# Two jobs of an output projection interleaved, both key groups turned by one transpose, and three LayerNorm statistics issued later

## The chip, the cores and the metric

The kernel runs on one core of a Trainium2 chip. The metric is the device time of one execution in microseconds (us), as the median of three runs. Five engines work side by side and meet only at semaphores: TensorE (PE, matrix products; PEld is its weight load), VectorE (DVE), ScalarE (ACT), GpSimd (POOL) and SyncE (SP), which issues loads. Each engine takes its instructions in the order written, and an instruction that waits holds all that stand behind it on its engine.

## The reference

Two layers of a backbone over 1024 latent tokens and 256 context tokens, width 1024. What matters here, per layer `l`:

```python
k_l = rope(rms_norm(heads(p_lat[1], 2), k_gain[l]))          # 2 key heads of 64, 1280 tokens with the context
o_lat = blocked_attention(q_l, k_all, v_all)                 # 8 query heads, 4 to a key head
merged = sigmoid(g_a) * br_a + sigmoid(g_b) * br_b + sigmoid(g_c) * br_c
out_lat = merged @ w_out[l]                                  # 1024 x 1024
h_lat = layer_norm(alpha * h_lat + gate[:, None, :] * out_lat, post_ln_g[l], post_ln_b[l])
```

The input projection gives queries, keys, values, gates and the inputs of two convolutional branches from one modulated stream `u`. The last layer needs the latent tokens alone, but keys and values of all 1280.

## The kernel before

**Layout and jobs.** Activations lie with features on the 128 partitions and tokens along the columns; 1024 features are 8 tiles (`KD`). A job gives one output tile of 128 features: over 8 slices `k` of the input features, three products (weights high times input high, weights low times high, high times low) are added up in PSUM, each in chunks of at most 512 columns. High and low parts are a float32 number split in two. `products` issues one slice, `job` all of them. Jobs alternate between two PSUM slots; `mm[par]` counts jobs done, `sfree[par]` slots read, `wsplit[par]` halves of weight tiles that GpSimd has split (`split`, L656 the copy to high, L658 the difference to low). SyncE loads a weight tile (`load`) once the tile two before it has been split. For most output jobs of layer 1 the split weights have buffers of their own (`okh`, `okl`).

**Keys.** The first six jobs of a layer are K, Q0, Q1, Q2, Q3 and V; all take 1280 columns in layer 0, and K and V alone do in layer 1. ScalarE evacuates a job's slot to `fc` (`evac`), and TensorE turns it to token order in pieces of up to four 128x128 transposes (`turn_piece`, L823), between the slices of a later job (`tokens_inside`, `keys_inside`). VectorE applies norm and rotation (`normed`). For keys, `k_out` (L1598) writes the result twice into `kd`, so that each key head stands in two copies side by side, and TensorE turns each key head in three pieces, six in all, one in front of each of slices 1 to 6 of the fourth job (`keys_inside`, `to_keys`). ScalarE writes the high part of a piece into `kT` over 128 partitions (`k_hi`, L1182), and VectorE overwrites partitions 64 to 127 with the low part (`k_lo`, L1612). Pieces and statistics alternate between two PSUM banks; a piece waits until the piece two before it has been read.

**Merge and output projection.** 24 jobs of 4 slices give the three branches; VectorE multiplies them with their gates and adds. The last of them yields, per output tile `j`, a merged tile whose high part ScalarE writes (`merged_hi`, into `Mh`) and whose low part VectorE writes (`merged_lo`, L1839, into `Ml`), counted by `s_mg`. The output projection then runs over two column groups: group 0 is 512 columns wide, group 1 the other 768 (512 in layer 1), 8 jobs each. Its first job waits for `s_mg` in front of each slice. ScalarE scales a finished job into `e` (`scaled`, L1409), VectorE adds the residual and the running sum (`z_sum`, L1889 to L1896; L1898 is its count of a finished sum). SyncE issues the residual's loads, and the weight load behind each, once `z_sum` has gone far enough.

**Statistics.** The LayerNorm's mean and variance are products with a matrix of equal entries (`stat`, L829) over a sum that VectorE has made. Those of group 0 are issued inside jobs of group 1 (`sums_inside`): the mean in front of slice 3 of its first job, the variance in front of slice 1 of its third (fourth in layer 1). Behind a mean, ScalarE copies it and VectorE subtracts and adds the squares (`deviations`, L1904, L1804; L1910 counts them); behind a variance come ScalarE's root (L1342), VectorE's reciprocal (L1795), the product (L1915) and the next layer's stream `Uh`, `Ul` (`next_u`).

**Early gate chunks.** Between the layers TensorE computes eight gate chunks of layer 1 (`gate_matmul`, L920), 24 products of 512 columns each, from the first column group of the new stream. GpSimd splits a chunk's weights once the chunk two before is done, and a chunk also waits until ScalarE has read the chunk two before it (`early_gate`, L1450). In layer 0 the mean of group 1 stands inside chunk 0 behind 12 products, its variance behind chunk 3. Then the first two jobs of layer 1 run their first 512 columns (`job_begun`), once chunk 6 has been read, and after that their other columns (`job_ended`).

## Time and profile before

| | |
|---|---|
| Median of three runs | 2679.32 us (2678.72 to 2680.15) |
| The profiled execution's own time | 2684.73 us |
| Its span, first to last instruction | 2682.9 us |
| TensorE, busy time | 2622.7 us (98%) |
| VectorE, busy time | 1726.5 us (64%) |
| Mean granted clock of TensorE | 0.992 |

The span is cut into instructions with a start and a duration; a bracket behind a row tells how long its engine stood idle before it and which engine, tile and line released it. Durations of matmuls overlap, so a stretch is measured from start to start. The granted clock is given as a share of 2.4 GHz.

### The profile page before, as it was taken

To read this page: it belongs to the slowest core of one execution; us is meant where nothing else is said; L and a number is where in the kernel's file an instruction comes from. 1 tells how busy PE (TensorE), PEld (TensorE's weight loads), DVE (VectorE), ACT (ScalarE), POOL (GpSimd) and SP (SyncE) were. 2 spreads that over 40 slices of the span, in tenths; PEclk is the share of its full clock that TensorE was granted. 3 is DMA by queue.
4 is the path that set the end of the run, shared out by engine and by line. 5 is a ranking of instruction groups with operands and counts; after the bars stand their busy time and mean duration, and the time that the engine had idled before them with its cause. 6 is when DMAs were issued, how large, how long until landed. Compare 5 with 4: busy or idle time off the path is not lost.

```text
span 2682.9 us, 32363 instructions
## 1 busy us (share of the span) xinstructions
PE 2622.7 (98%) x13218; PEld 2157.5 (80%) x13218; DVE 1726.5 (64%) x1788; ACT 845.5 (32%) x1220; POOL 1003.1 (37%) x883
## 2 busy tenths in 40 slices
PE   7999999999999999999999999999999999999997
PEld 4888888888887888888878778888888888887875
DVE  3756566655129988846657765777773399866755
ACT  3234444444200000034314433555552000006324
POOL 3632121211243333334575763212124455554550
PEclk8999999999999999999999999999999999999998
DMA  6011111111264011124333512110112211114432
GB/s 270 32 65 50 40 50 40 50 44 50 83 212 186 32 40 40 36 89 157 129 121 138 180 40 75 36 44 36 40 49 78 79 48 48 47 59 139 140 110 86
DMA packets 74595, 220.48 MB, mean 82 GB/s; under 512 B 8400, under 2 KB 11728, under 8 KB 73424
## 3 DMA queue, kind: packets, MB, share of 16 engines
q1 hardware_dynamic: 51984, 178.03, 19.4%
q10 hardware_dynamic: 22464, 40.38, 4.0%
q8 instruction: 105, 1.72, 0.3%
q14 instruction: 42, 0.34, 0.0%
HBM read 173.29 MB, written 45.09 MB: 81 GB/s over the span
## 4 chain that ended last, share of the span: by engine, by line
PE 90%; DVE 6%; ACT 1%; issue 1%; DMA 1%; POOL 0%; SPq 0%; ACTq 0%; DVEq 0%; POOLq 0%
PE PS L768 50%; PE PS L920 21%; PE PS L956 6%; PE PS L978 6%; PE PS L965 5%; DVE cv L1731 1%; DMA wmA<-wmod 1%; PE PS L829 1%; PE PS L942 1%; DVE e L1795 1%; PE PS L823 1%; DVE e L1804 1%; DVE kd L1598 0%; PE PS L844 0%; PE PS L1117 0%
## 5 line engine op out<-in xcount | busy, mean ns | idle before, releaser
L656 POOL CAST wh<-wraw 128x512 fp32r<-128x512 f32 (+1 forms) x394 | 321.7, 817 | 1211.6 <-PE PS L768 587.6
L658 POOL TENSOR_TENSOR wl<-wraw,wh 128x512 fp32r<-128x512 f32 (+1 forms) x394 | 570.4, 1448 | 31.5
L1731 DVE SCALAR_TENSOR_TENSOR cv<-hc,vec,cv 128x1024 f32<-128x1024 f32 x360 | 435.7, 1237 | 8.8
L768 PE MATMUL PS<-Uh,wh 128*128 128x512 f32 (+1 forms) x1536 | 429.1, 375 | 7.4 <-ACT Uh L1146 5.8
L768 PE MATMUL PS<-Uh,wl 128*128 128x512 f32 (+1 forms) x1536 | 422.6, 371 | 0.0
L768 PE MATMUL PS<-Ul,wh 128*128 128x512 f32 (+1 forms) x1536 | 421.2, 370 | 0.0
L1697 DVE TENSOR_TENSOR PTl<-PS,PTh 128x512 fp32r<-128x512 f32 x328 | 226.8, 691 | 280.0 <-ACT PTh L1261 279.4
L920 PE MATMUL PS<-Uh,wh 128*128 128x512 f32 (+1 forms) x960 | 358.0, 373 | 2.2 <-POOL wl L658 2.2
L920 PE MATMUL PS<-Uh,wl 128*128 128x512 f32 (+1 forms) x960 | 357.4, 372 | 0.0
L920 PE MATMUL PS<-Ul,wh 128*128 128x512 f32 (+1 forms) x960 | 357.2, 372 | 0.0
L1261 ACT ACTIVATE PTh<-PS 128x512 fp32r<-128x512 f32 x328 | 196.2, 598 | 447.7 <-PE PS L965 447.0
L768 PEld LDWEIGHTS PS<-Uh,wh 128*128 128x128 f32 x1536 | 266.7, 189 | 65.1 <-issue 11.2
L768 PEld LDWEIGHTS PS<-Uh,wl 128*128 128x128 f32 x1536 | 267.5, 189 | 53.5
L768 PEld LDWEIGHTS PS<-Ul,wh 128*128 128x128 f32 x1536 | 266.8, 188 | 53.6
L1659 DVE TENSOR_REDUCE nm<-PS 128x1 f32<-128x1280 f32 (+1 forms) x144 | 195.7, 1364 | 36.3 <-PE PS L956 36.2
L920 PEld LDWEIGHTS PS<-Uh,wh 128*128 128x128 f32 x960 | 180.8, 188 | 37.9 <-POOL wl L658 3.6
L920 PEld LDWEIGHTS PS<-Ul,wh 128*128 128x128 f32 x960 | 180.7, 188 | 34.3
L920 PEld LDWEIGHTS PS<-Uh,wl 128*128 128x128 f32 x960 | 180.7, 188 | 34.0
L965 PE MATMUL PS<-ident,Pr 128*128 128x128 f32 x1312 | 197.2, 273 | 0.1
L965 PEld LDWEIGHTS PS<-ident,Pr 128*128 128x128 f32 x1312 | 161.0, 141 | 43.3 <-DVE qTl L1651 5.3
L1238 ACT ACTIVATE Pr<-PS,nm 128x1280 f32<-128x1280 f32 (+1 forms) x144 | 177.2, 1232 | 18.5 <-DVE nm L1659 18.5
L956 PE MATMUL PS<-kT,qTh 128*128 128x512 f32 (+1 forms) x400 | 150.9, 378 | 2.7 <-DVE qTl L1651 1.9
(164 smaller groups left out, 3538.7 us busy)
## 6 DMA issues: line engine op xcount, KB each, us to landing
wraw<-w SPq DMA_DIRECT2D x156, 512.0 KB, 3.4
graw<-stg ACTq DMA_DIRECT2D x88, 256.0 KB, 2.0
wmB<-wmod SPq DMA_DIRECT2D x32, 512.0 KB, 7.0
e<-graw SPq DMA_DIRECT2D x24, 640.0 KB, 4.0
wraw<-w SPq DMA_DIRECT2D x48, 256.0 KB, 4.1
e<-graw SPq DMA_DIRECT2D x24, 512.0 KB, 3.6
wmA<-wmod SPq DMA_DIRECT2D x8, 1024.0 KB, 12.1
hL<-hT_in SPq DMA_DIRECT2D x8, 640.0 KB, 22.0
```

What stands on the lines that cost most here:

```text
L656: nc.gpsimd.tensor_copy(hi[:, s], wraw[par][:, s]).then_inc(whi[par], 1)
L658: nc.gpsimd.tensor_tensor(lo[:, s], wraw[par][:, s], hi[:, s].bitcast(F32), ALU.subtract).then_inc(wsplit[par], 1)
L768: ins = mmul(PS[:, at + c:at + c + m], w[:, k * P:(k + 1) * P], x[:, k, c0 + c:c0 + c + m], start=(first and a == 0), stop=(last and a == 2))
L920: ins = mmul(PS[:, FB[x % 2]:FB[x % 2] + m], w[n % 2][:, k * P:(k + 1) * P], u[:, k, c:c + m], start=(r == 0), stop=(r == 23))
L956: ins = mmul(PS[:, s0 + c:s0 + c + m], x[un % 2][:, h * P:(h + 1) * P], kT[:, g, k0 * P + c:k0 * P + c + m], start=(a == 0), stop=(a == 1))
L965: ins = nc.tensor.transpose(PS[:, PT0[bank] + h * P:PT0[bank] + (h + 1) * P], Pr[:, un % 2, h, kt * P:(kt + 1) * P], ident[:])
L978: ins = mmul(PS[:, O0:O0 + 512], Vt[:, k0 + kt, g, :], x[b][:], start=(kt == 0 and a == 0), stop=(kt == nk - 1 and a == 1))
L1238: fn(Pr[:, g, h, :nk * P], PS[:, s0:s0 + nk * P], ACT.Exp, bias=nm[:, m:m + 1], accum_out=rs[:, g, h:h + 1]).then_inc(s_exp, 1)
L1261: fn(PTh[(sb + step) % 3][:], PS[:, PT0[bank]:PT0[bank] + 512], ACT.Copy).then_inc(pt_hi[bank], 1)
L1659: nc.vector.reduce_max(nm[:, m:m + 1], PS[:, s0:s0 + nk * P], AX_X, negate=True).then_inc(s_nm, 1)
L1697: tt(PTl[b][:], PS[:, PT0[bank]:PT0[bank] + 512], PTh[b][:].bitcast(F32), ALU.subtract).then_inc(pt_free[bank], 1)
L1731: ins = stt(cv[:, i, c0:c0 + n], hc[:, i, CPAD * who + c0 + tap:CPAD * who + c0 + tap + n], vec[:, l, wt:wt + 1], cv[:, i, c0:c0 + n], ALU ...
```

## The change

It has three parts.

1. In the output projection's column group 0, the first two jobs are issued in one interleaved order: slices 0 to 5 of the first, 0 and 1 of the second, 6 of the first, 2 and 3 of the second, 7 of the first, 4 to 7 of the second. Each slice waits for its own `s_mg` and, at slices 0 and 4, for its half of the weights.
2. `k_out` writes the roped keys once. The three pieces that are turned, in front of slices 2, 3 and 5 of the fourth job, hold both key heads, one in partitions 0 to 63 and the other in 64 to 127. ScalarE copies each half into partitions 0 to 63 of that head's part of `kT`, VectorE writes each low part to partitions 64 to 127.
3. In layer 0, the variance of column group 0 is issued in front of slice 4 of the third job of group 1, not slice 1; the mean of group 1 behind 20 products of gate chunk 0, not 12; the variance of group 1 behind 8 products of gate chunk 4, not at the end of chunk 3.

```diff
--- before.py
+++ after.py
@@ -60,10 +60,10 @@
 NV = V_BM + 3 * KD
 
 
-O_K, O_Q0, O_KT0, O_KT1, O_Q1, O_Q2, O_Q3, O_V = range(8)
+O_K, O_Q0, O_KT, O_Q1, O_Q2, O_Q3, O_V = range(7)
 QKV_OPS = (O_K, O_Q0, O_Q1, O_Q2, O_Q3, O_V)
-O_CMEAN, O_CVAR, N_OPS = 8, 9, 14
-O_OMEAN, O_OVAR = (10, 12), (11, 13)
+O_CMEAN, O_CVAR, N_OPS = 7, 8, 13
+O_OMEAN, O_OVAR = (9, 11), (10, 12)
 
 
 
@@ -89,7 +89,7 @@
 
 
 def op_width(l, op):
-    return TALL if l == 0 or op in (O_K, O_V, O_KT0, O_KT1) else LAT
+    return TALL if l == 0 or op in (O_K, O_V, O_KT) else LAT
 
 
 def group(l, g):
@@ -355,7 +355,7 @@
 
 
         e = [at(f"e{i}", [P, EW], F32, rE + i * EW * 4) for i in range(6)]
-        kd = at("kd", [P, NTOK, NKV, 2, HD], F32, rE + 2 * EW * 4)
+        kd = at("kd", [P, TALL], F32, rE + 2 * EW * 4)
         stg = [at(f"stg{i}", [P, 512], F32, rE + i * 2048) for i in range(2)]
         qd = [at(f"qd{i}", [P, 4, 2, HD], F32, rE + 4096 + i * 2048) for i in range(2)]
         qTh = [at(f"qTh{i}", [P, 512], F32R, rE + 8192 + i * 2048) for i in range(2)]
@@ -461,7 +461,7 @@
         s_sq = sem("squares")
         s_ms = sem("mean_square")
         s_rstd = sem("rstd")
-        s_kd = sem("k_duplicated")
+        s_kd = sem("k_roped")
         s_vhi = sem("v_hi")
         s_khi = sem("k_hi")
         s_kv = sem("kv_ready")
@@ -869,9 +869,9 @@
                     pe.wait_ge(s_fc, 6 * l + n + 1)
                     turn_piece(l, op, i, lambda t: fc[n % 2][:, t * P:(t + 1) * P])
 
-                def to_keys(g, i):
+                def to_keys(i):
                     pe.wait_ge(s_kd, l + 1)
-                    turn_piece(l, O_KT0 + g, i, lambda t: kd[:, t, g].rearrange("p a d -> p (a d)"))
+                    turn_piece(l, O_KT, i, lambda t: kd[:, t * P:(t + 1) * P])
 
                 def tokens_inside(op, ks):
                     def hook(k):
@@ -880,10 +880,8 @@
                     return hook
 
                 def keys_inside(k):
-                    if 1 <= k < 4:
-                        to_keys(0, k - 1)
-                    if 4 <= k < 7:
-                        to_keys(1, k - 4)
+                    if k in (2, 3, 5):
+                        to_keys((2, 3, 5).index(k))
 
                 def tokens_q23_inside(k):
                     if 1 <= k < 4 and k - 1 < len(pieces(l, O_Q2)):
@@ -994,7 +992,7 @@
                 to_tokens(O_V, 2)
                 gate_slice(("a", 3))
                 wait_slot(pe, j0 + 5)
-                pe.wait_ge(s_kv, 3 * l + 2)
+                pe.wait_ge(s_kv, 2 * l + 1)
                 for h in range(4):
                     scores(0, h)
                     if h == 3:
@@ -1002,7 +1000,7 @@
                             wait_piece(pe, f)
                         q_fill(1)
                     gate_slice(("p", h))
-                pe.wait_ge(s_kv, 3 * (l + 1))
+                pe.wait_ge(s_kv, 2 * (l + 1))
                 for step, (un, kt) in enumerate(order):
                     nk = units[un][3]
                     if kt == 0:
@@ -1085,12 +1083,25 @@
 
                 nxt = l + 1 < DEPTH
                 c0, w = group(l, 0)
-                job(j0 + I_OUT, w, Mh[l], Ml[l], lambda k: pe.wait_ge(s_mg, KD * l + k + 1))
-                for j in range(1, KD):
+
+                n0 = j0 + I_OUT
+                for n, ks in ((n0, range(6)), (n0 + 1, (0, 1)), (n0, (6,)), (n0 + 1, (2, 3)), (n0, (7,)),
+                              (n0 + 1, range(4, KD))):
+                    par = n % 2
+                    for k in ks:
+                        if k == 0:
+                            pe.wait_ge(sfree[par], jobs_of(n) - 1)
+                        if k in (0, KD // 2):
+                            pe.wait_ge(wsplit[par], n // 2 * 2 + 2 * k // KD + 1)
+                        pe.wait_ge(s_mg, KD * l + k + 1)
+                        ins = products(n, w, k, Mh[l], Ml[l], k == 0, k == KD - 1)
+                    if k == KD - 1:
+                        ins.then_inc(mm[par], 1)
+                for j in range(2, KD):
                     job(j0 + I_OUT + j, w, Mh[l], Ml[l])
                 c0, w = group(l, 1)
                 for j in range(KD):
-                    job(j0 + I_OUT + KD + j, w, Mh[l], Ml[l], sums_inside((0, 3), (2, 1) if nxt else (3, 1), j), c0)
+                    job(j0 + I_OUT + KD + j, w, Mh[l], Ml[l], sums_inside((0, 3), (2, 4) if nxt else (3, 1), j), c0)
 
                 def last_mean():
                     pe.wait_ge(s_csum, 6 * l + 5)
@@ -1102,12 +1113,12 @@
                     pe.wait_ge(s_u, 2 * KD)
                     for i in range(N_PRE):
                         for r in range(24):
-                            if (i, r) == (0, 12):
+                            if (i, r) == (0, 20):
                                 last_mean()
+                            if (i, r) == (4, 8):
+                                pe.wait_ge(s_csum, 6 * l + 6)
+                                stat(l, O_OVAR[1], e[5])
                             gate_matmul(J0[l + 1] - N_PRE + i, chunk_base(l + 1) - N_PRE + i, r, 0, GRP)
-                        if i == 3:
-                            pe.wait_ge(s_csum, 6 * l + 6)
-                            stat(l, O_OVAR[1], e[5])
                 else:
                     last_mean()
                     (f, c, n), = pieces(l, O_OVAR[1])
@@ -1176,10 +1187,12 @@
                         act.wait_ge(s_ms, 5 * l + i)
                     fn(sq[:, :Tn], raw[i % 2][:, :Tn], ACT.Square).then_inc(s_sq, 1)
 
-                def k_hi(g):
-                    for f, c, n in pieces(l, O_KT0 + g):
+                def k_hi():
+
+                    for f, c, n in pieces(l, O_KT):
                         act.wait_ge(t_done, f + 1)
-                        fn(kT[:, g, c:c + n], tbank(f, n), ACT.Copy).then_inc(s_khi, 1)
+                        for g in range(NKV):
+                            fn(kT[0:HD, g, c:c + n], tbank(f, n)[g * HD:(g + 1) * HD], ACT.Copy).then_inc(s_khi, 1)
 
                 def v_hi(which):
                     for f, c, n in [pieces(l, O_V)[i] for i in which]:
@@ -1207,8 +1220,7 @@
                 evac(2)
                 if l > 0:
                     act.wait_ge(s_hst, 16 * 2 * KD)
-                k_hi(0)
-                k_hi(1)
+                k_hi()
                 evac(3)
                 square(O_Q1)
                 evac(4)
@@ -1247,7 +1259,7 @@
                 v_hi((2,))
                 gate_out(("a", 3))
                 act.wait_ge(s_q, 4 * (l + 1))
-                act.wait_ge(s_kv, 3 * (l + 1))
+                act.wait_ge(s_kv, 2 * (l + 1))
                 for h in range(4):
                     exps(0, h)
                     if h == 3:
@@ -1594,11 +1606,7 @@
                     return dst(Tn)
 
                 def k_out(Tn):
-                    for a in range(2):
-                        ins = tt(kd[:, :, :, a, :].rearrange("p t g d -> p (t g) d"),
-                                 qa[:].rearrange("p (h d) -> p h d", d=HD),
-                                 qb[:].rearrange("p (h d) -> p h d", d=HD), ALU.add)
-                    ins.then_inc(s_kd, 1)
+                    tt(kd[:], qa[:], qb[:], ALU.add).then_inc(s_kd, 1)
 
                 def q_out(i):
                     def f(Tn):
@@ -1606,11 +1614,13 @@
                            qb[:, :Tn].rearrange("p (t c) -> p t c", c=P), ALU.add).then_inc(s_q, 1)
                     return f
 
-                def k_lo(g):
-                    for i, (f, c, n) in enumerate(pieces(l, O_KT0 + g)):
-                        dve.wait_ge(s_khi, 6 * l + 3 * g + i + 1)
-                        tt(kT[HD:P, g, c:c + n], tbank(f, n)[HD:P], kT[HD:P, g, c:c + n].bitcast(F32),
-                           ALU.subtract).then_inc(t_free[f % 2], 1)
+                def k_lo():
+                    for i, (f, c, n) in enumerate(pieces(l, O_KT)):
+                        for g in range(NKV):
+                            dve.wait_ge(s_khi, 6 * l + 2 * i + g + 1)
+                            ins = tt(kT[HD:P, g, c:c + n], tbank(f, n)[g * HD:(g + 1) * HD],
+                                     kT[0:HD, g, c:c + n].bitcast(F32), ALU.subtract)
+                        ins.then_inc(t_free[f % 2], 1)
                     wait_piece(dve, f)
                     dve.sem_inc(s_kv, 1)
 
@@ -1627,8 +1637,7 @@
                 mean_square(0, TALL)
                 normed(0, TALL, e[0], e[1], k_out)
                 mean_square(1, T)
-                k_lo(0)
-                k_lo(1)
+                k_lo()
                 if l > 0:
                     dve.wait_ge(s_hst, 16 * 2 * KD)
                 normed(1, T, e[4], e[5], q_out(0))
```

## Rows read from the trace of the kernel before

**Rows 1.** The page, busy time of each engine.
```profile
PE 2622.7 (98%) x13218; PEld 2157.5 (80%) x13218; DVE 1726.5 (64%) x1788; ACT 845.5 (32%) x1220; POOL 1003.1 (37%) x883
```

**Rows 2.** TensorE's waits over the span: us in total, times, longest.
```profile
PE PS L768 <- DVE Ml L1839: 5.2, 4, 1.5
PE PS L829 <- DVEq L1898: 4.3, 4, 2.3
PE PS L823 <- DVE kd L1598: 3.4, 2, 2.6
PE PS L829 <- DVEq L1910: 2.4, 2, 1.5
```

**Rows 3.** Windows: length, each engine's busy time (count), granted clock, DMA share, GB/s.
```profile
1353.80:1357.10 3.30, 3.30 (x9) 2.55 (x8) 0.69 (x1) 0.69 (x1) 2.10 (x2) 0.52 0.00 0
...
1562.40:1565.70 3.30, 3.22 (x10) 2.72 (x11) 2.02 (x4) 0.60 (x1) 1.86 (x1) 0.53 0.01 2
...
2565.40:2569.20 3.80, 3.77 (x10) 2.96 (x11) 0.69 (x1) 0.69 (x1) 3.64 (x4) 0.55 0.00 0
...
1466.00:1520.00 54.00, 48.44 (x200) 36.85 (x200) 48.18 (x33) 23.17 (x33) 44.59 (x32) 1.00 0.39 133
```

**Rows 4.** Timeline of TensorE, layer 0, second job: start, duration, group, count.
```profile
53.90 0.60 PE L823 MATMUL PS<-ident,fc 128*128 128x128 f32 x4
...
56.09 0.60 PE L823 MATMUL PS<-ident,fc 128*128 128x128 f32 x4
...
61.95 0.75 PE L768 MATMUL PS<-Uh,wh 128*128 128x512 f32 x3
...
63.69 0.75 PE L768 MATMUL PS<-Uh,wh 128*128 128x512 f32 x3
```

**Rows 5.** Timeline of VectorE, layer 1: the two writes of the keys.
```profile
1559.53 2.89 DVE L1598 TENSOR_TENSOR kd<-qa,qb 128x1280 f32<-128x1280 f32 x2
```

**Rows 6.** Timeline of TensorE, layer 1, fourth job and the next turn of tokens.
```profile
1558.33 0.63 PE L768 MATMUL PS<-Uh,wh 128*128 128x512 f32 x2
...
1578.71 0.60 PE L823 MATMUL PS<-ident,fc 128*128 128x128 f32 x4
```

**Rows 7.** Timeline of TensorE, first output job of layer 0 and of layer 1.
```profile
1345.48 0.39 PE L768 MATMUL PS<-Mh,wh 128*128 128x512 f32 x1
...
1350.99 0.50 PE L768 MATMUL PS<-Mh,wh 128*128 128x512 f32 x1 [1.17 <-DVE Ml L1839]
...
1353.48 0.50 PE L768 MATMUL PS<-Mh,wh 128*128 128x512 f32 x1 [1.53 <-DVE Ml L1839]
...
2565.43 0.63 PE L768 MATMUL PS<-Mh,okh 128*128 128x512 f32 x1 [1.25 <-DVE Ml L1839]
```

**Rows 8.** Timeline of ScalarE: reads of the second output jobs, and a root.
```profile
1361.60 0.69 ACT L1409 ACTIVATE e<-PS,mod 128x512 f32<-128x512 f32 x1 [6.03 <-PE PS L768]
...
1416.32 0.69 ACT L1342 ACTIVATE e<-PS,eps 128x512 f32<-128x512 f32 x1
...
2573.45 0.69 ACT L1409 ACTIVATE e<-PS,mod 128x512 f32<-128x512 f32 x1 [5.81 <-PE PS L768]
```

**Rows 9.** Timeline of GpSimd: first half of the third output job's weights, layer 0.
```profile
1355.61 1.82 POOL L658 TENSOR_TENSOR wl<-wraw,wh 128x512 fp32r<-128x512 f32 x1
```

**Rows 10.** Timeline of TensorE, early gate chunks and first job of layer 1.
```profile
1470.08 1.56 PE L829 MATMUL PS<-e,ones 128*128 128x512 f32 x4 [1.54 <-DVEq L1898]
...
1519.87 0.50 PE L768 MATMUL PS<-Uh,wh 128*128 128x512 f32 x1 [0.26 <-ACT stgP L1450]
```

**Rows 11.** Timeline of VectorE, output projection of layer 0 and early gate chunks.
```profile
1418.28 3.35 DVE L1795 RECIPROCAL e<-e 128x512 f32<-128x512 f32 x1
...
1474.54 0.95 DVE L1904 TENSOR_TENSOR Z<-Z,e 128x768 f32<-128x768 f32 x1
...
1476.70 2.04 DVE L1904 TENSOR_TENSOR Z<-Z,e 128x768 f32<-128x768 f32 x1
```

**Rows 12.** Timeline of GpSimd: split for the last output job of layer 0.
```profile
1454.82 0.61 POOL L656 CAST wh<-wraw 128x512 fp32r<-128x512 f32 x1 [5.27 <-DMA wraw<-w]
```

## The prediction

> **What bounds the kernel.** The order of reading: the page's busy shares, the waits of TensorE, TensorE's timeline around each wait, the granted clock of the same stretches, and then the other engines' timelines for what is late behind each wait. TensorE is busy for 98% of the span [rows 1], so the time is TensorE's instruction stream plus its gaps. A change can save time only by taking instructions out of that stream, by closing a gap, or by keeping its clock up; faster work elsewhere counts only where TensorE waits for it. The waits that the change touches are few [rows 2]: Ml 5.2 us in four waits, the duplicated keys kd 3.4 us in two, and two releases by a semaphore step of VectorE (L1898, the sums; L1910, the squares), 4.3 and 2.4 us in all.
>
> The waits are not the whole price. After the kd wait of layer 1 and the Ml waits of both layers, the granted clock is 0.53, 0.52 and 0.55 of full speed for 3.3 to 3.8 us [rows 3], which is the 1.2 GHz level, and matmuls take nearly twice their spacing there. Whoever adds only the waits misses about 1.6 us at each of the three places.
>
> **Units.** One k slice of a 1280-wide job is 63.69 - 61.95 = 1.74 us [rows 4], nine matmuls. In proportion, a slice of 1024 columns takes 1.40 us and one of 512 columns 0.70 us (0.232 us a matmul). A slice with a piece of four transposes in front takes 56.09 - 53.90 = 2.19 us, so the piece costs 0.45 us, and a piece of two half of that, 0.22.
>
> **Keys turned once.** Per layer, three pieces (10 transposes) go: 0.45 + 0.45 + 0.22 = 1.1 us of TensorE's stream, with no cover, so it all counts. VectorE writes the roped keys once and not twice, and the first turn moves from slice 1 of the fourth projection job to slice 2.
> Layer 0: the wait of 3.4 - 2.6 = 0.8 us goes, since a write takes 1.45 us or more [rows 5] and the keys are asked for a slice later too. With the piece cost 1.9 us.
> Layer 1: the job starts at 1558.33 [rows 6]. The next turn of tokens, at 1578.71, lies ten slices and six pieces later. Ten slices are 14.0 us and the pieces 2.2, so 16.2 of the 20.4 us is work; 4.2 us are lost, 2.6 in the wait and 1.6 in the slow clock behind it. After the change one write starts at 1559.53 and ends 1.45 us later [rows 5], at 1560.98; TensorE asks at 1558.33 + 2.80 = 1561.13. The margin of 0.15 us is thin but a miss costs only its own length, without the slow clock. So 4.2 + 1.1 = 5.3 us; bounds 4.8 and 5.4.
> ScalarE and VectorE still make six copies and six subtractions per layer (half the pieces, each once per key group, now 64 partitions wide in ScalarE's case). The copies of group 1 go from the upper half of the partitions to the lower, a form that the trace does not show for ScalarE. I price it as the copy of before, since nothing there is late: ScalarE's next work is the evacuation at the job's end, and VectorE's next the queries' norm. The cover is three slices of TensorE between the last piece and the job's end, 4 us or more in either layer; bounds zero and, if each copy took twice its time, still zero.
>
> **Second job's slices first.** Layer 0: the first slice starts at 1345.48, slice 6 waits for Ml until 1350.99, slice 7 until 1353.48 [rows 7], and the second job is over when ScalarE begins to read it at 1361.60 [rows 8], some 0.2 us after its last issue. Sixteen slices are 11.2 us, so 15.9 - 11.2 = 4.7 us are lost. In the new order slice 6 comes behind eight slices, at 1351.1, just after its operand. Slice 7 comes behind eleven, at 1353.2, and still waits 0.3 us for 1353.48, as VectorE's chain of Ml is not moved. Behind it stand five slices in all, 3.5 us: the third job can start at 1357.0 instead of 1361.4, 4.4 us sooner.
> What is late next: the weights. GpSimd splits the third job's weights once the first job is done, and had the first half at 1355.61 + 1.82 = 1357.43 [rows 9] for a job whose end was near 1354.9. The new first job ends 0.5 us sooner, so the half is there at 1356.9: no wait, with nothing to spare. The fourth job's load is issued behind the first sum of Z, about 4 us before it lands, and its first half comes 2.5 us later, at 1362.6 to 1363.0, against the need at 1362.6. I subtract 0.3 us: 4.1 us, bounds 3.2 and 4.4.
> The second job's own weights are split from 1345.8 on, and its slot is read free by then; its slices 0 and 1 wait for nothing. ScalarE's first scaling, the only reader queued behind the first job, starts 0.5 us sooner.
> Layer 1: the weights of most of these jobs lie split in buffers of their own. Slice 7 waited until 2565.43 [rows 7] and the second job was read at 2573.45 [rows 8]. In the new order the third job can start at 2565.43 + 3.5 = 2568.9 instead of 2573.25: 4.3 us, bounds 3.7 and 4.5.
>
> **Statistics later, layer 0 only.** Three statistics move: the variance of the first column group (0.9 us wait), the mean of the second (1.5) and its variance (1.5), 3.9 us of waits [rows 2, 10], or 4.5 with the refilling of the array. Each stands three slices or eight matmuls later, enough to hide its wait. But ScalarE and VectorE wait for the statistic itself.
> First: the variance is issued 2.2 us later (three slices of 1.05, less the wait). ScalarE's root, which ran from 1416.32 for 0.69 us [rows 8], is then done near 1419.1, and VectorE's reciprocal, which followed other work at 1418.28 [rows 11], comes 0.8 us later; the idle time in front of its next sum takes some of that. That chain releases the loads. The load for the last job of the group landed only for a split that starts at 1454.82 and needs 1.9 us [rows 12], half a microsecond before TensorE asks. With TensorE 1.1 us further on and VectorE 0.3 to 1.0 us later, TensorE waits there for what it saved. I count -0.1 us, bounds -0.7 and +1.1.
> Second: among the early gate chunks GpSimd starts its next splits about 2 us sooner, because chunk 0 ends sooner. VectorE's 768-wide subtraction took 0.95 us beside an idle GpSimd and 2.04 us beside a busy one [rows 11], so two more shared microseconds cost VectorE about one. The squares then end a microsecond later, the variance with them, and behind it root, reciprocal and new stream. ScalarE's read of gate chunk 6 stands behind that chain, and TensorE waits for it until 1519.87 with the first job of layer 1 [rows 10]. So the last wait ends by the VectorE and ScalarE chain, whichever place the statistics have. I count -0.7 us, bounds -1.5 and +3.5. The chain's later results, the last columns of the new stream, are asked for two half jobs on, so they stay hidden.
> The Trainium skill, GPSIMD Engine Reference, section Specifications, says that GpSimd's SBUF interfaces are shared with VectorE and contend with instructions of two SBUF inputs; by that rule an earlier split always charges these subtractions and squares. By the rule the chain is about 1 us later and the move worth nothing; without it the three waits would be saved and the time be 5.3 us lower. The trace agrees with the rule, 0.95 against 2.04 us.
> Together -0.8 us.
>
> **The sum.** 1.9 + 5.3 + 4.1 + 4.3 - 0.8 = 14.8 us. The profiled execution took 2684.73 us with a span of 2682.9, so this execution would be 2669.9; it is 5.4 us above the median of the runs, 2679.32, and the steps are differences inside the span. The median becomes 2664.5 us, 0.55% less.
>
> **Rivals.**
> 1. The statistics give what their waits say, +4.5 instead of -0.8: 2659.2 us. For it: all three waits end by VectorE. Against: TensorE already stands at 1519.87 for ScalarE, 0.3 us, so a saving ahead of that point turns into a longer wait there. Chance 0.15.
> 2. The slow stretches of the clock stay, because some other short gap sets them off. Three times 1.6 us less: 10.0 us, 2669.3 us. For it: 0.3 us of Ml wait stays in layer 0. Against: at each of the three places the clock is full until the wait and falls just behind it. Chance 0.06.
> 3. The weights hold the output projection of layer 0: SyncE's loads and GpSimd's splits keep their pace, so the third and fourth jobs start as before and 4.1 us are given back: 2668.6 us. For it: both come within 0.4 us of the need. Against: both are released by the first job's end, which comes sooner. Chance 0.07.
> 4. Slower: in the early gate stretch TensorE, ready for chunk 4, waits about 2.6 us in one piece for ScalarE's read of chunk 2, as long as the wait in front of which the keys lost their clock, and the clock stays at the 1.2 GHz level to the start of layer 1. Each matmul then costs 0.43 instead of 0.23 us, 0.2 us more. The sum is used up after 74 such matmuls, and the kernel is 5.4 us slower after 101; if all 144 of four chunks and two half jobs ran so, it would be 14 us slower, 2693 us. Against: three waits of 1.2 to 1.5 us in this stretch leave the granted clock at 1.00 now [rows 3], and the slow stretches seen last under 4 us. Chance 0.02. In its mild form, one slow stretch of 1.6 us, it hides under the wait at the start of layer 1.
> 5. The change brings nothing, as the new copies of the keys or the bank turns stall the fourth job by as much as they save, and the projection's gain is half eaten: within 5 us of before. Chance 0.04.
> The forecast has 0.66.
>
> **Numbers.** Within 0.2% (5.4 us) is about what a measurement of this kernel cannot tell from no change. The forecast's own range from the bounds of its terms is 2661 to 2668. Rivals 1 to 3 reach from 2659.2 to 2669.3; with them the range is 2659 to 2670. Faster by over 0.2%: forecast and rivals 1 to 3, 0.94. Same: 0.04. Slower: 0.02.
>
> **What would show it.** Right: no TensorE wait for kd and at most 0.5 us for Ml; granted clock at 1.00 where it was 0.52 to 0.55; the fourth job of layer 1 shorter by 5.3 us; the second output job of each layer done within 12 us of the first's start. Right for the statistics: the wait at the first job of layer 1 is longer, 1 us or more, behind ScalarE's read of a gate chunk, and the last output job of layer 0 waits for GpSimd. Wrong: a wait at slice 2 of the fourth job over 0.3 us; a granted clock near 0.5 among the gate chunks; long ScalarE copies into the keys; or the stretch from the first statistic to layer 1 shorter by 3 us.

## The result

The changed kernel took 2673.49 us (median of 10 runs, 2671.32 to 2674.26), beside 2679.89 us for the kernel before in its 10 runs; the ratio is 0.9969 [0.9961, 0.9977], so 8.3 us less, with an interval of 6.2 to 10.5 (the two medians alone differ by 6.4). The forecast was 14.8 us less and a range that ended at 2670. The sign was right, the size was not. The profiled execution took 2674.26 us with a span of 2672.5, 10.4 us less than the span of before.

**The bound is the same.** Busy time of each engine, from the page of the changed kernel, against [rows 1]:

```profile
span 2672.5 us, 32315 instructions
PE 2616.0 (98%) x13198; PEld 2151.6 (81%) x13198; DVE 1721.0 (64%) x1786; ACT 846.1 (32%) x1220; POOL 1005.5 (38%) x883
```

Twenty TensorE instructions are gone, ten transposes in each layer, and 6.7 us of its busy time; the rest of the 10.4 us are gaps.

**TensorE's waits** over the span (total, times, longest), against [rows 2]:

```profile
PE PS L918 <- ACT stgP L1462: 4.9, 2, 3.9
PE PS L829 <- DVEq L1907: 2.8, 3, 2.3
PE PS L768 <- POOL wl L658: 2.4, 2, 1.5
...
PE PS L768 <- ACT stgP L1462: 1.6, 1, 1.6
...
PE PS L768 <- ACT e L1421: 1.0, 1, 1.0
```

The 5.2 us for Ml and the 3.4 us for the duplicated keys are gone, as the change means. So are the 2.4 us for VectorE's squares. New are 4.9 us for ScalarE's read of an early gate chunk, 1.6 us for such a read at the first job of layer 1, and 1.0 us for a slot of the output projection.

**The windows** that had the slow clock [rows 3], and one new one (length, busy time of PE, PEld, DVE, ACT, POOL, granted clock, DMA share, GB/s):

```profile
1350.00:1353.70 3.70, 3.57 (x16) 2.59 (x16) 2.27 (x1) 0.31 (x1) 1.20 (x2) 1.00 0.00 0
1353.70:1357.00 3.30, 3.29 (x15) 2.38 (x14) 0.79 (x2) 1.07 (x2) 3.14 (x4) 1.00 0.36 105
1559.00:1562.40 3.40, 3.40 (x21) 2.71 (x19) 3.25 (x5) 1.19 (x2) 0.91 (x1) 1.00 0.40 146
2553.00:2565.00 12.00, 12.00 (x52) 9.39 (x51) 8.12 (x5) 2.20 (x3) 11.68 (x9) 1.00 0.24 79
1491.00:1494.50 3.50, 3.35 (x9) 2.46 (x10) 1.75 (x2) 0.00 (x1) 2.92 (x2) 0.67 0.20 75
```

The clock is full through all three places, in 3.3 us fifteen matmuls where there were nine. It falls to 0.67 at a new one, behind the 3.9 us wait among the early gate chunks.

**Keys and output order.** TensorE at the first output job of layer 0 and of layer 1, and the turn of the keys and the next turn of tokens in layer 1 (against [rows 6, 7]):

```profile
1344.32 0.39 PE L768 MATMUL PS<-Mh,wh 128*128 128x512 f32 x1
...
1352.33 0.50 PE L768 MATMUL PS<-Mh,wh 128*128 128x512 f32 x1
...
1560.19 0.60 PE L823 MATMUL PS<-ident,kd 128*128 128x128 f32 x4
...
1572.47 0.60 PE L823 MATMUL PS<-ident,fc 128*128 128x128 f32 x4
...
2552.98 0.39 PE L768 MATMUL PS<-Mh,okh 128*128 128x512 f32 x1
```

and ScalarE's reads of the second output jobs, against [rows 8]:

```profile
1356.12 0.69 ACT L1421 ACTIVATE e<-PS,mod 128x512 f32<-128x512 f32 x1 [2.04 <-PE PS L768]
...
2564.56 0.69 ACT L1421 ACTIVATE e<-PS,mod 128x512 f32<-128x512 f32 x1 [2.06 <-PE PS L768]
```

From first slice to read is 11.80 us instead of 16.12 in layer 0 and 11.58 instead of 15.78 in layer 1. The single write of the keys is done before they are asked for: VectorE ran it from 1558.58 for 1.49 us, and the turn starts at 1560.19 with no wait.

```profile
1558.58 1.49 DVE L1609 TENSOR_TENSOR kd<-qa,qb 128x1280 f32<-128x1280 f32 x1
```

**The early gate chunks**, TensorE, against [rows 10]:

```profile
1453.14 0.59 PE L768 MATMUL PS<-Mh,wh 128*128 128x512 f32 x2 [0.93 <-POOL wl L658]
...
1461.64 0.39 PE L918 MATMUL PS<-Uh,wh 128*128 128x512 f32 x1
...
1466.30 1.45 PE L829 MATMUL PS<-e,ones 128*128 128x512 f32 x4
...
1491.15 0.47 PE L918 MATMUL PS<-Uh,wh 128*128 128x512 f32 x1 [3.92 <-ACT stgP L1462]
...
1493.81 2.36 PE L829 MATMUL PS<-e,ones 128*128 128x512 f32 x4
...
1518.96 0.50 PE L768 MATMUL PS<-Uh,wh 128*128 128x512 f32 x1 [1.64 <-ACT stgP L1462]
```

In the kernel before, the first early gate chunk and the variance of group 1 are

```profile
1465.58 0.40 PE L920 MATMUL PS<-Uh,wh 128*128 128x512 f32 x1
...
1495.04 1.56 PE L829 MATMUL PS<-e,ones 128*128 128x512 f32 x4 [1.52 <-DVEq L1910]
```

The mean (1466.30) and the variance (1493.81) no longer wait. In place of their two waits of 1.5 us stand the 3.92 us in front of chunk 4, a variance that takes 2.36 us and not 1.56, as it runs in the slow clock, and 1.64 us at layer 1 instead of 0.26.

**Where the 10.4 us come from.** The distances between starts that both timelines show, in us:

| stretch | before | after | change | forecast |
|---|---|---|---|---|
| start to the first turn of tokens, layer 0 | 53.90 | 55.22 | +1.32 | 0 |
| to the first gate chunk (keys) | 75.03 | 73.01 | -2.02 | -1.9 |
| to the first output slice, layer 0 | 1216.55 | 1216.09 | -0.46 | 0 |
| to the read of the second output job (order) | 16.12 | 11.80 | -4.32 | -4.4 |
| to the first early gate chunk (weights, first statistic) | 103.98 | 105.52 | +1.54 | +0.3, +0.1 |
| to the first job of layer 1 (mean, variance) | 54.29 | 57.32 | +3.03 | +0.7 |
| to the first scores, layer 1 (keys) | 107.57 | 102.24 | -5.33 | -5.3 |
| to the first output slice, layer 1 | 930.23 | 931.78 | +1.55 | 0 |
| to the read of the second output job (order) | 15.78 | 11.58 | -4.20 | -4.3 |
| to the read of the last output job | 78.80 | 78.82 | +0.02 | 0 |
| to ScalarE's last operation | 27.50 | 25.91 | -1.59 | 0 |
| sum | | | -10.46 | -14.8 |

Of the missing 4.3 us, 3.5 are more loss than forecast between the read of layer 0's second output job and layer 1 (+4.57 against +1.1), and 0.8 are what stretches that the change does not touch sum to, with both signs. Of the 1.55 us ahead of layer 1's output projection, 0.8 are one wait for GpSimd's split, behind a weight load that landed later (1.50 us against 0.66 before); the 1.59 us at the end go with a granted clock of 0.81 in the 10 us that begin 5.6 us behind the read of the last output job (2649 to 2659), against 0.63 in the 9 us at the same place before (2658 to 2667).

### The profile page after: what moved, and what is told of

It is laid out like the page before. It is cut to its first block, busy times and chain, and to the rows that moved or that the text cites. A ratio compares the mean times of both kernels' runs of the same rounds, so it can differ in the third digit from the quotient of the medians.

```text
span 2672.5 us, 32315 instructions
## 1 busy us (share of the span) xinstructions
PE 2616.0 (98%) x13198; PEld 2151.6 (81%) x13198; DVE 1721.0 (64%) x1786; ACT 846.1 (32%) x1220; POOL 1005.5 (38%) x883
## 4 chain that ended last, share of the span: by engine, by line
PE 91%; DVE 5%; ACT 1%; DMA 1%; issue 1%; SPq 0%; POOL 0%; ACTq 0%; DVEq 0%
PE PS L768 51%; PE PS L918 21%; PE PS L954 6%; PE PS L976 6%; PE PS L963 5%; DVE cv L1740 1%; DMA wmA<-wmod 1%; DVE e L1804 1%; PE PS L829 1%; DVE Z L1924 1%; PE PS L940 1%; PE PS L823 1%; PE PS L844 0%; DVE e L1813 0%; DMA wraw<-w 0%
```

## Experiments

Distances are: A, first output slice of layer 0 to the read of the second output job; B, from there to the first early gate chunk; C, from there to the first job of layer 1; all in us of the profiled execution. Profiled executions of kernels that have the same code in a stretch agree to 0.1 us in A and C and to 0.5 us in B, so in A, B and C these show what the medians can't (in layer 1 they differ by more, as said below): all 60 timed executions of the kernel before lay between 2676.92 and 2687.75 us, with a median of 2681.97.

| kernel | A | B | C | median (runs) | ratio to before |
|---|---|---|---|---|---|
| before | 16.12 | 103.98 | 54.29 | 2681.97 (60) | |
| changed | 11.80 | 105.52 | 57.32 | 2673.49 (10) | 0.9969 [0.9961, 0.9977] |
| keys_only | 16.11 | 103.98 | 54.30 | 2676.25 (11) | 0.9980 [0.9971, 0.9988] |
| order_only | 11.79 | 104.23 | 54.29 | 2675.90 (11) | 0.9980 [0.9972, 0.9989] |
| stats_only | 16.14 | 105.69 | 57.29 | 2687.46 (9) | 1.0022 [1.0012, 1.0032] |
| keys_order | 11.80 | 104.23 | 54.29 | 2669.04 (5) | 0.9954 [0.9940, 0.9968] |
| undo_s1 | 11.79 | 104.23 | 57.24 | 2671.67 (4) | 0.9959 [0.9944, 0.9974] |
| undo_s2 | 11.80 | 105.83 | 54.82 | 2670.40 (4) | 0.9950 [0.9933, 0.9966] |
| undo_s3 | 11.81 | 105.42 | 58.36 | 2674.13 (7) | 0.9970 [0.9959, 0.9981] |
| late_split | 11.81 | 105.88 | 55.73 | 2673.21 (5) | 0.9961 [0.9948, 0.9974] |
| read2_again | 11.80 | 105.76 | 57.03 | 2672.07 (6) | 0.9963 [0.9950, 0.9975] |
| reads_sooner | 11.80 | 104.43 | 50.36 | 2664.33 (4) | 0.9933 [0.9917, 0.9950] |
| reads_places_before | 11.80 | 104.26 | 57.13 | 2670.46 (4) | 0.9954 [0.9939, 0.9969] |

**The three parts alone.** keys_only is the change without its output order and with the three statistics where they were; order_only and stats_only are the kernel before with one part each, keys_order the change without the statistics:

```diff
-  for j in range(KD): job(..., sums_inside((0, 3), (2, 4) if nxt else (3, 1), j), c0)
+  for j in range(KD): job(..., sums_inside((0, 3), (2, 1) if nxt else (3, 1), j), c0)
-  if (i, r) == (0, 20): last_mean()
+  if (i, r) == (0, 12): last_mean()
-  if (i, r) == (4, 8): pe.wait_ge(s_csum, 6 * l + 6); stat(l, O_OVAR[1], e[5])
+  (behind chunk 3) pe.wait_ge(s_csum, 6 * l + 6); stat(l, O_OVAR[1], e[5])
```

> The keys part alone on the kernel before. Both theories: 2.0 us less in layer 0 and 5.3 us less in layer 1, 7.3 us less in all (ratio 0.9973); no TensorE wait for kd, and the granted clock at 1.00 just behind the first turn of layer 1. Between the first output job and the first job of layer 1 the distance stays at 174.4 us.

> The interleaved first two output jobs alone. Theory A (the statistics' new places lose it): 4.3 us less in each layer and kept, 8.5 us in all (ratio 0.9968); first output job to first job of layer 1 is 170.1 us, against 174.4. Theory B (the chain of VectorE and ScalarE to layer 1 starts from something that does not come sooner, so layer 0's gain is lost whatever the statistics do): 4.2 us less, and that distance stays at 174 us.

> The three moved statistics alone. Theory A: they lengthen the chain of ScalarE and VectorE that layer 1 waits for, 4 us slower (ratio 1.0015), distance from the first output job to the first job of layer 1 about 178 us. Theory B: they are without effect, within 1 us of before. If their three waits had counted, 4.5 us faster.

> The whole change without its moved statistics. Theory A: 15.8 us less (ratio 0.9941), 4 to 5 us better than the whole change. Theory B: like the whole change, 8 to 11 us less (ratio 0.996 to 0.997).

Keys and order do what was forecast in their own stretches, alone and together: A falls from 16.12 to 11.8 us, B grows by 0.25 us for the weights of the fourth job, and C stays. The statistics alone cost 1.7 us in B and 3.0 us in C, 4.7 us, and their kernel is slower than before, with an interval that leaves out 1. In the changed kernel they cost nearly the same, 105.52 - 104.23 = 1.3 us and 57.32 - 54.29 = 3.0 us. So in A, B and C the parts add up, and the place of the miss is the statistics. The medians agree less well with the forecasts: keys_only gains 5.7 us (7.3 expected), order_only 6.1 us (8.5 expected, and its 0.9968 lies outside the interval), keys_order 12.9 us (15.8 expected; its interval holds 0.9941 and touches the 0.996 of the other theory too). Which theory holds is read from the distances.

**Which of the three.** undo_s1 has the first group's variance back at its place, undo_s2 the second group's mean, undo_s3 its variance, all else as in the change (each only the lines of the diff above that belong to it). The 205.5 and 204.2 us in the expectation of undo_s1 mean the 105.5 and 104.2 us of B.

> The whole change, but the variance of column group 0 back in front of slice 1. If this move loses what it saves at the loads of the last jobs: the distance from the read of the second output job to the first early gate chunk goes back from 205.5 to 204.2 us, that from the first gate chunk to layer 1 stays at 57.3, 1.3 us less than the whole change in all. If the move itself is sound: 205.5 stays or grows by its wait of 0.9 us.

> The changed kernel with only the second group's mean put back behind 12 matmuls of the first early gate chunk. Theory A (the later mean is what makes the chain late, because GpSimd's splits then fall on VectorE's subtractions): the distance from the first early gate chunk to layer 1 falls from 57.3 to 54.8 us (54.3 to 55.3), TensorE waits for VectorE's sums at the mean 1.5 us again. Theory B (the later variance and what stands behind it are the loss, the mean's place is free): the distance stays at 57 or above.

> The whole change, but the variance of column group 1 back at the end of chunk 3. Theory P (its place behind chunk 4's read is what costs: TensorE can't issue it when the squares are ready, and the clock falls): the distance from the first gate chunk to layer 1 falls from 57.3 to 55.5 us. Theory Q (GpSimd's earlier split, which follows from the mean's new place, costs the chain its time): it stays at 56.5 to 57.3 us.

undo_s1 brings B back to 104.23, so the first statistic costs 1.3 us (1.7 in stats_only). In the changed kernel the loss comes as two waits, 1.01 us for ScalarE's read of a slot (at 1443.51) and the 0.93 us for GpSimd's split at 1453.14; in stats_only as one of 2.53 us for GpSimd's split. GpSimd's work on those weights starts with

```profile
1451.03 0.61 POOL L656 CAST wh<-wraw 128x512 fp32r<-128x512 f32 x1 [5.37 <-DMA wraw<-w]
```

which is 94.9 us behind the read of the second output job, where it was 1454.82 - 1361.60 = 93.2 [rows 8, 12]. In keys_order and undo_s1, with the statistic at its old place, it is 93.3 and 93.2. The reciprocal had moved from 56.7 us behind that read (56.9 in keys_order and undo_s1) to 57.8:

```profile
1413.88 3.35 DVE L1804 RECIPROCAL e<-e 128x512 f32<-128x512 f32 x1 [0.83 <-ACTq L1357]
```

undo_s2 brings C from 57.32 to 54.82, 2.5 us: the later mean is most of the loss. undo_s3 missed both of its theories, 58.36 us where 55.5 or 56.5 to 57.3 were expected: with the mean late, the variance at its old place waits 5.75 us for VectorE's squares and C is 1.0 us longer.

```profile
1493.16 2.93 PE L829 MATMUL PS<-e,ones 128*128 128x512 f32 x4 [5.75 <-DVEq L1919]
```

The clock falls behind this wait: the four matmuls take 2.93 us and not 1.45.

**Why the later mean costs.** In every kernel the mean's four matmuls end 6.05 to 6.11 us behind the start of the first early gate chunk, wherever it stands; the eight matmuls that pass it take the place of its wait. What changes is chunk 0, which ends 1.9 us sooner, and with it GpSimd's next splits. GpSimd's timeline in the changed kernel, from the end of chunk 0 on:

```profile
1469.10 0.64 POOL L656 CAST wh<-wraw 128x512 fp32r<-128x512 f32 x1 [1.95 <-PE PS L918]
1469.82 1.88 POOL L658 TENSOR_TENSOR wl<-wraw,wh 128x512 fp32r<-128x512 f32 x1
...
1474.49 1.34 POOL L656 CAST wh<-wraw 128x512 fp32r<-128x512 f32 x1
1475.92 1.88 POOL L658 TENSOR_TENSOR wl<-wraw,wh 128x512 fp32r<-128x512 f32 x1
1477.75 1.34 POOL L656 CAST wh<-wraw 128x512 fp32r<-128x512 f32 x1
1479.17 1.87 POOL L658 TENSOR_TENSOR wl<-wraw,wh 128x512 fp32r<-128x512 f32 x1
```

VectorE's timeline in the same stretch, against [rows 11]:

```profile
1470.47 1.65 DVE L1810 COPY e<-e 128x768 f32<-128x768 f32 x1
1472.04 1.36 DVE L1913 TENSOR_TENSOR Z<-Z,e 128x768 f32<-128x768 f32 x1
1473.32 2.04 DVE L1813 TENSOR_TENSOR e<-e,e 128x768 f32<-128x768 f32 x1
1475.29 1.36 DVE L1913 TENSOR_TENSOR Z<-Z,e 128x768 f32<-128x768 f32 x1
1476.57 2.04 DVE L1813 TENSOR_TENSOR e<-e,e 128x768 f32<-128x768 f32 x1
...
1489.56 3.30 DVE L1813 TENSOR_TENSOR e<-e,e 128x768 f32<-128x768 f32 x2
```

In the kernel before, the first square's copy on VectorE, GpSimd's next split, and the last two squares on VectorE are

```profile
1474.06 0.56 DVE L1801 COPY e<-e 128x768 f32<-128x768 f32 x1
...
1474.84 1.11 POOL L656 CAST wh<-wraw 128x512 fp32r<-128x512 f32 x1 [3.76 <-PE PS L920]
...
1491.62 3.31 DVE L1804 TENSOR_TENSOR e<-e,e 128x768 f32<-128x768 f32 x2
```

The last two squares in undo_s2, on VectorE:

```profile
1487.02 3.31 DVE L1813 TENSOR_TENSOR e<-e,e 128x768 f32<-128x768 f32 x2
```

GpSimd starts 2.8 us behind the mean's start (1469.10 - 1466.30), not 4.76 us (1474.84 - 1470.08) as before. The copy that took 0.56 us beside an idle GpSimd takes 1.65, the subtraction 1.36 where it took 0.95, and from there both engines run in step: a pair of VectorE's operations starts every 3.25 us, and so does a half of GpSimd's split. The sums of squares are ready at 1489.56 + 3.30 = 1492.86, 26.56 us behind the mean; in undo_s2 at 1490.33, 24.86 us behind its mean at 1465.47; before, 24.85. Of these 1.7 us the copy is 1.1 and the subtraction 0.4; behind them both kernels keep the same step.

late_split tests this: the changed kernel, but GpSimd waits with chunk 2's split until VectorE has done the first square's copy (L1812 there).

```diff
  for n in range(j0 + I_CONF + 6, ...):
+     if n == J0[1] - N_PRE + 2:
+         pool.wait_ge(s_lacc, 20 * l + KW + KD + 1)
      split(n)
```

> The whole change, with GpSimd held in front of the split for gate chunk 2 until VectorE has copied the first square, which is where it began before. Theory Q: VectorE's seven subtractions and additions are done 1.3 us sooner, and the distance from the first gate chunk to layer 1 falls from 57.3 to 56 us, though TensorE waits 2 us longer for chunk 2. Theory P: the chain is no faster, and the distance stays at 57.3 us or grows.

The squares are ready 23.7 us behind the mean, 2.9 us sooner than in the changed kernel. So the start of GpSimd's split against the mean sets when the squares are ready. C falls to 55.73 us, 1.6 us less, though TensorE now waits 3.1 us in one piece for the split itself. The medians don't show this gain: 2673.21 us beside 2673.49.

```profile
1487.07 3.33 DVE L1815 TENSOR_TENSOR e<-e,e 128x768 f32<-128x768 f32 x2
...
1493.55 1.45 PE L831 MATMUL PS<-e,ones 128*128 128x512 f32 x4
```

The variance doesn't follow the squares here. They are ready at 1490.40 and it is issued 3.15 us later, as TensorE is not there sooner. The wait of 3.92 us in front of chunk 4 and the slow clock behind it are gone. So the 1.6 us is no clean price of the sooner squares, but of all that the early split brings with it.

**The wait in front of chunk 4 and its slow clock.** ScalarE's read of chunk 2 stood behind all squares and held chunk 4 for 3.92 us. read2_sooner takes this wait away:

```diff
-  group_squares(1, range(5, KD)); early_gate(2)
+  group_squares(1, range(5, 6)); early_gate(2); group_squares(1, range(6, KD))
```

> The changed kernel with one thing altered: ScalarE's read of early gate chunk 2 stands ahead of its last two squares (6 and 7) and not behind them, so that chunk 4 need not wait 3.9 us for it. Theory A (the chain mean, subtractions, squares, variance sets the end; the wait for the read only stands in front of it): the wait moves to the variance and VectorE's sums, the distance from first early gate chunk to layer 1 stays 57.3 us (57.0 to 57.7), the time within 1 us of the changed kernel. Theory B (the place of the read and the slow clock behind the 3.9 us wait are the loss): the distance falls to 55.0 (54.5 to 55.7), and the kernel is 2 us or more faster than the changed one.

> The kernel of read2_sooner once more, as its profiled execution ran with every matmul at about six times its time and gives no distances. Its timed runs had a ratio of 0.9954 [0.9937, 0.9970] to before. Theory A (the chain behind the mean sets the end of the stretch): distance from first early gate chunk to layer 1 57.0 to 57.7 us. Theory B (the place of the read and the slow clock behind it are the loss): 54.5 to 55.7 us.

The profiled execution of the first of these took 12302 us, with 128x512 matmuls of 1.4 us on average where they take 0.4 us (3.5 times, not the six that the expectation says), so its distances say nothing; its timed executions had a ratio of 0.9954 [0.9937, 0.9970]. In the second C is 57.03 us: the wait moved to the variance (TensorE's waits, 1400 to 1560 us),

```profile
PE PS L829 <- DVEq L1920: 3.2, 1, 3.2
```

and the clock fell behind that one. So taking the wait away in front of chunk 4 gives nothing back, as another wait of the same kind takes its place. What counts is when the variance ends. From its end to the first job of layer 1 are 22.8 us in the changed kernel (1518.96 - 1496.17) and in stats_only, undo_s1, undo_s2, late_split and read2_again too, within 0.05 us, and 23.3 before and in keys_order. That is the chain of root, reciprocal, new stream and ScalarE's read of chunk 6 behind it. In undo_s3 it is 24.1 us and layer 1 begins without a wait.

The 3.03 us in C are then, from the rows of before and of the changed kernel:

- The squares are ready 31.22 us behind the first gate chunk (1492.86 - 1461.64) and not 29.35 (1494.93 - 1465.58): 1.9 us, 1.7 of them against the mean.
- The variance is issued 0.95 us behind that and not 0.11, as eight matmuls of chunk 4 stand in front of it: 0.8 us.
- It takes 2.36 us and not 1.56: 0.8 us.
- The chain behind it is 0.5 us shorter.

The slow clock is in the second and third of these. From the start of chunk 4 to the end of the variance are 5.02 us in the changed kernel (1496.17 - 1491.15), and 3.42 in undo_s2 and in late_split, where the clock is full there. So it costs 1.6 us, about half of the loss in C. It need not fall on the variance: in undo_s1 it fell on the eight matmuls ahead (clock 0.51), the variance took 1.45 us, and C is 57.24 all the same. No run takes the slow clock away and leaves the rest, so its share is read from rows and not tested. The later variance costs 0.5 us even with the mean at its place (undo_s2 against keys_order).

**A version that beats both.** If that chain sets the start of layer 1, ScalarE's reads must not stand behind it. reads_sooner is keys_order with the mean late, the variance in front of chunk 5, and ScalarE's reads between the squares:

```diff
-  if (i, r) == (0, 12): last_mean()
+  if (i, r) == (0, 20): last_mean()
+  if (i, r) == (5, 0): (wait for the squares; the variance, formerly behind chunk 3)
-  squares 0-1, read 0, squares 2-4, read 1, squares 5-7, read 2, root, reads 3 and 4, new stream 0, read 5, new stream 1, read 6
+  squares 0-1, read 0, square 2, read 1, squares 3-4, read 2, squares 5-6, read 3, square 7, read 4, root, read 5, new stream 0, read 6, new stream 1
```

> Keys and interleaved jobs, the variance of group 0 where it was, the mean of group 1 behind 20 products of chunk 0, its variance behind chunk 4, and ScalarE's reads of the gate chunks 1 to 6 put ahead of squares, root and new stream, so that no chunk waits for them. If the reads are what holds TensorE: first gate chunk to layer 1 in about 51 us against 54.3 before and 57.3 after, and about 3 us less than keys and order alone (ratio 0.994). If the chain to the new stream holds it in any case: the time moves to a wait for the new stream in the first jobs of layer 1, and the whole is within 1 us of keys and order alone.

> Keys and output order of the change, the three statistics where they were before, and only ScalarE's order of reads and squares as in the version with the reads sooner. That version had a distance of 50.4 us from the first early gate chunk to layer 1, against 54.3 of the statistics' old places with the old order. Theory A (places and order of reads need each other: the waits at the mean and at the variance, 1.5 us each, are still there): 53.7 to 54.3 us. Theory B (the order of reads alone gives the gain): 50.4 to 51.5 us.

TensorE's waits in reads_sooner from 1400 to 1560 us:

```profile
PE PS L918 <- POOL wl L658: 2.1, 4, 0.6
PE PS L829 <- DVEq L1921: 0.9, 1, 0.9
```

There are no others in that window, and layer 1 begins without one. C is 50.36 us, which is TensorE's own work (192 gate matmuls of 0.232 us, two statistics of 1.45 us, 47.4 us) and 2.9 us more. The median is 2664.33 us, 9 us below the change. The squares are not sooner, 26.6 us behind the mean; they are only no longer waited for.

reads_places_before has this order of ScalarE's work with the statistics at their old places (except that read 4 stands behind the root, not ahead of it), and both theories missed: 57.13 us. Squares that stand behind a read of a chunk come later, and the variance waits for them behind chunk 3 (the same view of this kernel):

```profile
PE PS L829 <- DVEq L1921: 4.5, 2, 3.6
```

So neither half is any good alone. The statistics' later places cost 3.0 us with the old order of reads, the new order of reads costs 2.8 us with the old places, and the two together gain 3.9 us. The comparison isn't quite clean: 3.0 us is the price with the variance behind 8 products of chunk 4, and reads_sooner has it in front of chunk 5, a place that was not run with the old order of reads.

## Why the prediction was wrong, point by point

- **The bound and the unit prices** held: 0.45 us for a piece of four transposes and 0.70 us for a slice of 512 columns gave the stretches to 0.1 us.
- **Keys**, layer 0: 1.9 us forecast, 2.0 found. Layer 1: 5.3 forecast, 5.33 found in this pair of executions, the slow clock included (see below). ScalarE's copies were priced as those of before; the twelve new ones, half of them from the upper partitions to the lower, have a median of 0.592 us and a longest of 0.598, and those of before a median of 0.597.
- **Order**: layer 0 4.4 us less 0.3 for the weights; 4.32 and 0.25 found. Layer 1 4.3; 4.20 found in this pair, the slow clock included. The 0.3 us at slice 7 was there too: it starts 0.3 us late, at 1352.33.
- **The slow clock, priced at 1.6 us in three places,** was read from one execution, and not every execution has it. stats_only keeps the old keys and has the same wait in layer 1, and keys_only keeps the old order and has the same waits for Ml in layer 1; the clock stays at 1.00 behind both (a row and the window behind it, each):

```profile
1568.39 0.66 PE L823 MATMUL PS<-ident,kd 128*128 128x128 f32 x4 [2.57 <-DVE kd L1598]
1568.39:1571.69 3.30, 3.30 (x19) 2.82 (x20) 2.08 (x4) 1.20 (x2) 1.94 (x1) 1.00 0.01 2
...
2560.18 0.50 PE L768 MATMUL PS<-Mh,okh 128*128 128x512 f32 x1 [1.26 <-DVE Ml L1836]
2560.18:2563.48 3.30, 3.30 (x14) 2.74 (x15) 0.69 (x1) 0.69 (x1) 3.14 (x4) 1.00 0.00 0
```

  Their stretches are 105.98 us and not 107.57, and 14.22 us and not 15.78. So for the median the two layer 1 terms were too large by up to 1.6 us each, and that the stretches above agree with them is in part the luck that the profiled execution of before had all three slow places. In layer 0 the slow clock behind Ml is in all three profiles that have this wait before the second job, with A at 16.11 to 16.14.
- **Statistics: the step that failed.** The prediction said -0.8 us: -0.1 for the first and -0.7 for the second. Measured are -1.3 and -3.0 us, in a kernel of their own -1.7 and -3.0. Both mechanisms were named rightly: GpSimd's splits falling on VectorE, the chain that ends the last wait, the later loads of the last output job. Both sizes were wrong, and both lay outside their bounds on the side of loss, -0.7 and -1.5.
- In the first term the reciprocal was put 0.8 us later and part of that was taken to be absorbed, so that the loss cancelled the 0.9 us wait saved. The reciprocal came 1.1 us later and the split 1.7 us, and two waits of about a microsecond replaced one.
- In the second term the squares were put at 1 us later; it was 1.7 us against the mean. The estimate priced two more shared microseconds on the subtractions alone, but the largest part is the copy's 1.1 us. (The 0.95 us was also not quite beside an idle GpSimd: that subtraction began 0.3 us ahead of GpSimd's cast, at 1474.54 and 1474.84.) The slow clock, 1.6 us, was named only in rival 4 and there taken to hide. It doesn't hide, as the variance is itself a link of the chain that sets the end. The later variance, 0.5 us by itself, was taken as free.
- **The rule of the Trainium skill** from the GPSIMD Engine Reference, which the prediction weighed, pointed the right way; by it the chain was put 1 us later, and the rows give 1.7. The Trainium skill, SBUF — State Buffer, section Who interferes with whom, says that the port pair which the two engines share is an exclusive lock. The rows agree: both engines' cycles are 3.25 us long, while a half of GpSimd's split ahead of the subtractions, from 1461.93 to the next half at 1463.86, takes 1.93.
- **Rivals.** 1, the waits are saved: refuted by stats_only. 2, the slow clock stays: refuted, 1.00 at all three places. 3, the weights hold: refuted, 0.25 us of 4.1. 4 in its mild form came: a 3.92 us wait in front of chunk 4 for the read of chunk 2, the clock at 0.67 for 3.5 us, then full. Its strong form, a clock low up to layer 1, did not come. 5: refuted.
- **The range** of 2661 to 2668 us was to follow from the bounds of the terms, but the upper bounds add up to 20.8 us, which is 2658.5 us. That changes nothing here, as the measured time lies on the other side.
- **The signs to look for** told the truth: layer 1's wait grew past 1 us (1.64) and the last output job waited for GpSimd (0.93), and of the signs of being wrong, the clock fell among the gate chunks.
- **What stays open.** By the stretches that the change touches, it should gain 2.02 + 4.32 - 1.54 - 3.03 + 5.33 + 4.20 = 11.3 us; the median over all 60 runs of before is only 8.5 us higher. keys_order, with 15.8 us by the stretches it touches, gains 12.9 in the medians. The profiled execution of before, 2684.73 us, was 2.8 us above its median, as much as is missing. The two slow stretches of layer 1 that come and go, 1.6 us each, are of this size, and so is the scatter of the start and the tail in the table. How often the slow stretches occur in the executions without a trace, no run here shows.

## What to carry to other kernels

A wait on a statistic may be moved behind other work only if nobody's next step hangs on the statistic: price the whole chain to its last consumer, and count as moved too what the producer's earlier progress releases. When the waits of one chain are moved, reorder its consumers (here ScalarE's reads) in the same edit; each half alone lost about 3 us here and both together won 3.9. A saving that rests on the clock is worth its size times how often the slow stretch occurs, so look at more than one execution before you count it. Parts that share no stretch add up, so time them apart before shipping them as one: two of the three parts gained 13 us and the third gave back 4.

## What the runs showed of the hardware

- VectorE and GpSimd hold each other up. Side by side, VectorE's pair of 128x768 operations takes 3.25 us and GpSimd's cast and subtraction of 128x512 3.25 us as well, against 1.93 us for the latter without VectorE's subtractions; a 128x768 copy, which has one input, took 1.65 us beside GpSimd and 0.56 alone.
- Behind a single wait of 3.2 us (read2_again), 3.9 us (changed, undo_s1) or 5.8 us (undo_s3) the clock fell. The four matmuls of the variance took 2.9 us where they stood right behind the wait (read2_again, undo_s3) and 2.36 in the changed kernel, against 1.45. It was full again 3.1 us after the wait in undo_s3; in read2_again it had 0.50, the 1.2 GHz level, in the 3.5 us behind the wait (window below) and 0.73 in the next 4.5.
- The same wait doesn't always bring the clock down. Behind 2.6 us for kd it had 0.54 in the 3.3 us that follow in before and 1.00 in stats_only; behind the second wait for Ml in layer 1 (1.25 and 1.26 us) 0.53 in before and 1.00 in keys_only.
- One profiled execution of read2_sooner ran its 128x512 matmuls at 1.4 us on average where they take 0.4, at a granted clock shown as 1.00, and took 12302 us. Nothing in the trace says why; the same kernel took 2672.18 us in its next profiled execution.

The window of read2_again behind its wait for the squares (columns as above):

```profile
1492.00:1495.50 3.50, 3.35 (x6) 2.05 (x7) 0.03 (x1) 1.07 (x2) 1.16 (x1) 0.50 0.35 114
```
